# Attention whose inverse sums act on the results, and a last stage summed by identity products

**Trace summary.** One profiled execution on the slowest core, in us unless ns is written; L12 is line 12 of the kernel. 1 busy time (PEld: TensorE's weight loads), 2 busy tenths in 40 slices (PEclk: granted clock), 3 DMA queues, 4 the chain that ended last, 5 costly groups with the idle time before them and its releaser, 6 DMA issues.

```text
span 1594.7 us, 22574 instructions
## 1 busy us (share of the span) xinstructions
PE 1308.4 (82%) x7672; PEld 758.0 (48%) x7673; DVE 558.7 (35%) x1167; ACT 308.0 (19%) x760; POOL 195.8 (12%) x208
## 2 busy tenths in 40 slices
PE   2999998899999899999996399979787578698700
PEld 2545556667777656666674243334333233243300
DVE  3260026667766423333333601112211111122157
ACT  0111133444444301111121011111111011011100
POOL 1050000000000000000000111101111111010048
PEclk9999996799999999999996599989999799799855
DMA  9311020000002140100045339999989999999472
GB/s 343 122 67 53 0 51 1 1 1 1 2 1 54 56 156 0 40 27 28 27 165 222 147 134 401 397 346 391 395 326 407 393 385 399 356 382 396 147 282 92
DMA packets 88388, 286.86 MB, mean 180 GB/s; under 512 B 16257, under 2 KB 18689, under 8 KB 87201
## 3 DMA queue, kind: packets, MB, share of 16 engines
q1 hardware_dynamic: 73824, 264.84, 43.6%
q0 software_dynamic: 9504, 16.80, 2.9%
q10 hardware_dynamic: 4896, 2.71, 0.6%
HBM read 271.34 MB, written 29.88 MB: 189 GB/s over the span
## 4 chain that ended last, share of the span: by engine, by line
PE 77%; issue 8%; DVE 7%; POOL 2%; ACTq 2%; ACT 2%; DMA 1%; POOLq 0%; DVEq 0%; SPq 0%
PE psS L1572 12%; PE psS L1422 11%; PE psS L1287 7%; PE psS L1633 6%; PE psS L1551 5%; PE psT L1367 5%; PE psS L1339 4%; PE psM L1484 4%; PE psS L1616 2%; PE psT L1534 2%; PE psS L1564 2%; PE psS L1327 2%; PE psM L1386 2%; PE psS L1344 2%; PE psT L1217 2%
## 5 line engine op out<-in xcount | busy, mean ns | idle before, releaser
L1572 PE MATMUL psS<-w_gu,xgT 128*64 128x512 f32 x832 | 196.7, 627 | 33.3 <-issue 33.2
L504 POOL TENSOR_TENSOR rstd<-var,neghalf 128x1 f32<-128x1 f32 x32 | 46.5, 1453 | 731.9 <-DVE var L837 731.9
L1572 PEld LDWEIGHTS psS<-w_gu,xgT 128*64 128x64 f32 x832 | 60.9, 144 | 153.7 <-issue 153.7
L1367 PE MATMUL psT<-diag,prob 128*128 128x128 f32 (+1 forms) x816 | 114.8, 288 | 16.9 <-DVE diag L951 8.7
L1367 PEld LDWEIGHTS psT<-diag,prob 128*128 128x128 f32 (+1 forms) x816 | 103.3, 191 | 40.0 <-DVE diag L951 25.5
L1422 PE MATMUL psS<-w_o,yT 128*128 128x512 f32 x256 | 113.8, 600 | 3.7 <-DMA w_o<-in_w_o 3.7
L1287 PE MATMUL psS<-hT,w_in_sb 128*128 128x512 f32 x256 | 112.7, 601 | 1.5 <-ACT hT L632 1.5
L1633 PE MATMUL psS<-w_dn,actT 128*64 128x512 f32 x416 | 96.5, 599 | 1.2 <-issue 1.2
L1551 PE MATMUL psS<-w_gu,xgT 128*32 128x256 f32 x1152 | 79.2, 424 | 22.1 <-issue 22.1
L1287 PEld LDWEIGHTS psS<-hT,w_in_sb 128*128 128x128 f32 x256 | 49.2, 193 | 62.5 <-issue 60.5
L1339 PE MATMUL psS<-kcat,qcat 96*128 96x512 f32 (+3 forms) x192 | 78.7, 520 | 0.0
(11 more groups left out here) (303 smaller groups left out, 1852.2 us busy)
## 6 DMA issues: line engine op xcount, KB each, us to landing
w_gu<-in_w_gate_up SPq DMA_DIRECT2D x66, 2048.0 KB, 22.3
w_dn<-in_w_down SPq DMA_DIRECT2D x33, 2048.0 KB, 15.9
h_scratch<-hring SPq DMA_DIRECT2D x16, 512.0 KB, 4.4
pair<-expert_rows_scratch SPq DMA_DIRECT2D x8, 1024.0 KB, 12.5
hring<-h_scratch SPq DMA_DIRECT2D x12, 512.0 KB, 4.7
hring<-in_x SPq DMA_DIRECT2D x8, 512.0 KB, 8.9
w_in_sb<-in_w_in SPq DMA_DIRECT2D x1, 2560.0 KB, 25.5
w_mk_sb<-in_w_mk SPq DMA_DIRECT2D x1, 2048.0 KB, 15.6
```

What stands on the lines that cost most here:

```text
L504: nc.gpsimd.tensor_tensor(rstd[:, n:n + 1], var[:, n:n + 1], neghalf[:, 0:1], ALU.pow).then_inc(rstd_ready, 1)
L1367: ins = mm(psT[0:keys, n % 2, i * P:(i + 1) * P], block_, diag[:, m % 2, d, :], start=True, stop=True)
L1572: ins = mm(bank(2 + c)[c * HALF_P:(c + 1) * HALF_P, :], xgT[s][:, k, 0:HALF_P], w_gu[w][:, k, c * 512:(c + 1) * 512], start=(k == 0), stop ...
```

**Old kernel.**

| | us |
|---|---|
| measured, median of 3 (lowest, highest) | 1595.81 (1589.73, 1598.59) |
| the profiled execution's own time | 1596.53 |
| its span | 1594.7 |
| TensorE busy | 1308.4 (82%) |
| VectorE busy | 558.7 (35%) |
| ScalarE busy | 308.0 (19%) |
| GpSimd busy | 195.8 (12%) |

**Computes.**

```python
def mla_attention(...):            # 8 heads, blocks of 128 queries, 64 + 32 wide
    q_pe, k_pe = apply_rope(q_pe, cos, sin), apply_rope(k_rope, cos, sin)
    ...
        s = (q_nope @ k_nope.T + q_pe @ k_pe.T) * scale      # keys 0 to end of the block
        p = softmax(where(mask, s, -inf), axis=-1)
        outs.append(p @ v[:, :end])
...
def swa_sink_attention(...):       # 8 heads, 2 kv heads, band of 128, one sink per head
    p = softmax(concatenate([s, sink], axis=-1), axis=-1)[..., :-1]
    o = p @ vb
...
def reference(...):
    h = layer_norm(x, ln_in_g, ln_in_b)
    h = layer_norm(ALPHA * h + hybrid_mixer(h, ...), ln1_g, ln1_b)
    h = layer_norm(ALPHA * h + memory_cross_attention(h, mem, ...), ln2_g, ln2_b)
    h = layer_norm(ALPHA * h + hierarchical_moe(h, ...), ln3_g, ln3_b)   # two expert rows a token
    return h
```

**Change tried.** In the attention stage the probabilities are turned as they are, by plain transpositions. The inverse sums of all 8 heads of a result are taken at once, spread over PSUM by 8 small matmuls, copied to SBUF by ScalarE and multiplied onto the results by VectorE. Both results lie in one PSUM bank. A latent unit takes four heads in tiles 0 and 1, two in tiles 2 and 3, one in tiles 4 to 7. The key holds its rotary part twice, so that the query's products with cosine and sine are kept side by side (one VectorE operation in place of three) and the score matmul, 128 deep in place of 96, adds them. In the last stage TensorE adds the two expert rows in PSUM by products with the identity; VectorE adds the residual, takes the statistics and forms deviation times gain; ScalarE multiplies by the inverse deviation; GpSimd adds the bias. The diff, cut to its core:

```diff
+def heads_in(j):
+
+    return 4 if j < 2 else 2 if j < 4 else 1
...
-        for h in range(MLA_HEADS):
+        for h in range(0, MLA_HEADS, heads_in(j)):
...
+def closes_pair(u):
+
+    kind, j, h = u
+    return (kind == "m" and heads_in(j) > 1) or h % 2 == 1
+
+
+N_WEIGHED, WEIGHED_BY = 0, {}
+for u in SOFTMAXED:
+    WEIGHED_BY[u] = N_WEIGHED + 1
+    N_WEIGHED += closes_pair(u)
...
-        results = psM[0:MLA_V, :], psN[MLA_V:P, :]
+        results = psM[0:MLA_V, :], psM[MLA_V:P, :]
+
+        def result_no(u):
+            return 2 * u[1] + (u[0] == "m")
...
-            for t in range(NT + 2):
+            for t in range(NT + 1):
                 if t < NT:
-                    pool.wait_ge(first_added, t + 1)
-                    nc.gpsimd.tensor_tensor(h2_at(t), h2_at(t), pair[t][:, 1, :], ALU.add).then_inc(both_added, 1)
-                if 0 <= t - 1 < NT:
-                    rsqrt_of_variance(("out", t - 1))
-                if t - 2 >= 0:
-                    pool.wait_ge(scaled, t - 1)
-                    nc.gpsimd.tensor_tensor(h2_at(t - 2), h2_at(t - 2), gb3[:, 1, :], ALU.add).then_inc(out_ready, 1)
+                    rsqrt_of_variance(("out", t))
+                if t:
+                    pool.wait_ge(scaled, t)
+                    nc.gpsimd.tensor_tensor(h2_at(t - 1), h2_at(t - 1), gb3[:, 1, :], ALU.add).then_inc(out_ready, 1)
...
-                    w = (j + 1) * P
-                    nc.scalar.activation(prob[m % 3][:, 0:w], psS[:, n % 2, 0:w], ACT.Exp, bias=neg_max[:, m % 4, 0:1],
-                                         accum_out=sums_m[:, j % 2, h:h + 1]).then_inc(s_free[n % 2], 1)
+                    w, nh = (j + 1) * P, heads_in(j)
+                    for i in range(nh):
+                        ins = nc.scalar.activation(prob[m % 3][:, i * w:(i + 1) * w], psS[:, n % 2, i * (D // nh):i * (D // nh) + w], ACT.Exp,
+                                                   bias=neg_max[:, m % 4, i:i + 1], accum_out=sums_m[:, j % 2, h + i:h + i + 1])
+                    ins.then_inc(s_free[n % 2], 1)
...
-            def evac_result(u):
-
-                kind, j, h = u
-                actq.wait_ge(pv_full, N_SOFT[u] // 2 + 1)
-                tok = slice(j * P, (j + 1) * P)
-                chunks = slice(0, 4) if kind == "m" else slice(4, 8)
-                nc.scalar.copy(yT[0:MLA_V, chunks, tok], four(results[0]))
-                nc.scalar.copy(yT[MLA_V:P, chunks, tok], four(results[1])).then_inc(y_ready, 1)
...
+                    actq.wait_ge(ri_full, result_no(UNITS[t - 3]) + 1)
+                    nc.scalar.copy(spread[:, :], psN[:, :]).then_inc(spread_ready, 1)
...
+            for t in range(NT):
+                n = LN_NO["out", t]
+                actq.wait_ge(centred, t + 1)
+                actq.wait_ge(rstd_ready, n + 1)
+                nc.scalar.activation(h2_at(t), h2_at(t), ACT.Copy, scale=rstd[:, n:n + 1]).then_inc(scaled, 1)
...
-                    cos, sin = (cs[x, j * P:(j + 1) * P].unsqueeze(1).to_broadcast([ROPE, 4, P]) for x in (slice(NOPE, QK), slice(QK, P)))
-                    ps = psS[:, n % 2, 0:512]
-                    dst = qcat[NOPE:QK, j % 2, 4 * h:4 * h + 4, :]
-                    V.tensor_tensor(dst, four(ps[NOPE:QK, :]), cos, ALU.mult)
-                    settle(V.tensor_tensor(four(ps[QK:P, :]), four(ps[QK:P, :]), sin, ALU.mult))
-                    V.tensor_tensor(dst, dst, four(ps[QK:P, :]), ALU.add).then_inc(rope_read, 1)
+                    turns = cs[NOPE:P, j * P:(j + 1) * P].unsqueeze(1).to_broadcast([2 * ROPE, 4, P])
+                    V.tensor_tensor(qcat[NOPE:P, j % 2, 4 * h:4 * h + 4, :], four(psS[NOPE:P, n % 2, 0:512]), turns,
+                                    ALU.mult).then_inc(s_free[n % 2], 1)
...
-            def diagonals(u):
+            def one_over_sums(u):
 
                 kind, j, h = u
-                n, m = N_SCORE[u], N_SOFT[u]
+                r = rinv[:, result_no(u) % 2, :]
                 if kind == "m":
+                    n = N_SCORE[u]
                     dve.wait_ge(s_free[n % 2], n // 2 + 1)
-                    settle(V.reciprocal(rinv[:, 0:1], sums_m[:, j % 2, h:h + 1]))
+                    V.reciprocal(r, sums_m[:, j % 2, :]).then_inc(rinv_ready, 1)
                 else:
-                    dve.wait_ge(p_ready, 2 * j + h + 1)
-                    hs = slice(h * GQ, (h + 1) * GQ)
-                    settle(V.tensor_tensor(rinv[:, 0:GQ], sums_s[:, j % 2, hs], sink_e[:, j % 2, hs], ALU.add))
-                    settle(V.reciprocal(rinv[:, 0:GQ], rinv[:, 0:GQ]))
-                if m >= 2:
-                    prev = SOFTMAXED[m - 2]
-                    dve.wait_ge(t_full, CHUNK_NO[prev, chunks_of(prev) - 1] + 1)
-                for i in range(GQ if kind == "s" else 1):
-                    ins = V.tensor_scalar(diag[:, m % 2, i, :], ident[:, :], rinv[:, i:i + 1], None, ALU.mult)
-                ins.then_inc(diag_ready, 1)
-                dve.wait_ge(diag_ready, m + 1)
+                    dve.wait_ge(p_ready, 2 * j + 2)
+                    settle(V.tensor_tensor(r, sums_s[:, j % 2, :], sink_e[:, j % 2, :], ALU.add))
+                    V.reciprocal(r, r).then_inc(rinv_ready, 1)
+
+            def normalised(u):
+
+                kind, j, h = u
+                dve.wait_ge(spread_ready, result_no(u) + 1)
+                dve.wait_ge(pv_full, WEIGHED_BY[u])
+                chunks = slice(0, 4) if kind == "m" else slice(4, 8)
+                V.tensor_tensor(yT[:, chunks, j * P:(j + 1) * P], four(psM[:, :]), four(spread[:, :]), ALU.mult).then_inc(y_ready, 1)
...
-            for t in range(NT + 2):
-                if t < NT:
-                    dve.wait_ge(ld_pair[t], 16)
-                    if t == 4:
-                        dve.wait_ge(ld_h2_last, 64)
-                    V.scalar_tensor_tensor(h2_at(t), h2_at(t), ALPHA, pair[t][:, 0, :], ALU.mult, ALU.add).then_inc(first_added, 1)
-                if 0 <= t - 1 < NT:
-                    n = LN_NO["out", t - 1]
-                    r = n % 2
-                    dve.wait_ge(both_added, t)
-                    V.bn_stats(stats[:, r, 0, :], h2_at(t - 1)[:, 0:512])
-                    settle(V.bn_stats(stats[:, r, 1, :], h2_at(t - 1)[:, 512:D]))
-                    settle(V.bn_aggr(mv[:, r, :], stats[:, r, :, :]))
-                    V.tensor_scalar(var[:, n:n + 1], mv[:, r, 1:2], LN_EPS, None, ALU.add).then_inc(var_ready, 1)
-                if t - 2 >= 0:
-                    n = LN_NO["out", t - 2]
-                    h = h2_at(t - 2)
-                    dve.wait_ge(rstd_ready, n + 1)
-                    settle(V.tensor_scalar(h, h, mv[:, n % 2, 0:1], rstd[:, n:n + 1], ALU.subtract, ALU.mult))
-                    V.tensor_tensor(h, h, g_psum, ALU.mult).then_inc(scaled, 1)
+            for t in range(NT):
+                n = LN_NO["out", t]
+                r, h = n % 2, h2_at(t)
+                if t == 4:
+                    dve.wait_ge(ld_h2_last, 64)
+                dve.wait_ge(pair_summed, t + 1)
+                V.scalar_tensor_tensor(h, h, ALPHA, psS[:, t % 2, :], ALU.mult, ALU.add).then_inc(added, 1)
+                dve.wait_ge(added, t + 1)
+                V.bn_stats(stats[:, r, 0, :], h[:, 0:512])
+                settle(V.bn_stats(stats[:, r, 1, :], h[:, 512:D]))
+                settle(V.bn_aggr(mv[:, r, :], stats[:, r, :, :]))
+                V.tensor_scalar(var[:, n:n + 1], mv[:, r, 1:2], LN_EPS, None, ALU.add).then_inc(var_ready, 1)
+                V.scalar_tensor_tensor(h, h, mv[:, r, 0:1], g_psum, ALU.subtract, ALU.mult).then_inc(centred, 1)
...
+                    for i in range(nh):
+                        for c in range(0, w, 512):
+                            e = min(w, c + 512)
+                            ins = mm(ps[:, i * (D // nh) + c:i * (D // nh) + e], qcat[:, j % 2, h + i, :], kcat[:, h + i, c:e], start=True, stop=True)
...
-                pe.wait_ge(diag_ready, m + 1)
+                if kind == "m":
+                    pe.wait_ge(s_free[N_SCORE[u] % 2], N_SCORE[u] // 2 + 1)
+                else:
+                    pe.wait_ge(p_ready, 2 * j + h + 1)
...
-                    for i, (block_, d) in enumerate(blocks):
-                        ins = mm(psT[0:keys, n % 2, i * P:(i + 1) * P], block_, diag[:, m % 2, d, :], start=True, stop=True)
+                    for i, block_ in enumerate(blocks):
+                        ins = T(psT[0:keys, n % 2, i * P:(i + 1) * P], block_, ident[:, :])
...
+                if kind == "m" and heads_in(j) > 1:
+                    for i in range(0, heads_in(j), 2):
+                        for k in range(j + 1):
+                            for b in range(2):
+                                g = h + i + b
+                                ins = mm(results[b][:, g // 2 * P:(g // 2 + 1) * P], vmla[:, k, g * MLA_V:(g + 1) * MLA_V],
+                                         probT[m % 4][:, (i + b) * (j + 1) + k, :], start=(k == 0), stop=(k == j))
...
```

(129 more changed lines are left out.)

**Effect.** The edit saved 2.9% of the run time.

The changed kernel takes 1550.6 us (median of 4; 1546.3 to 1553.0) against 1597.2 us for the kernel before in the same comparison: ratio 0.9705, 95% interval 0.9653 to 0.9757. It is 47 us faster; 27 were forecast, and the time lies 1.4 us under the stated range.

What follows compares the result with a forecast made beforehand. It took TensorE's waits on the per-head chain to bound early attention, and VectorE and GpSimd trading each tile twice the last stage: 1596 - 14 - 13 = about 1569 us, range 1552 to 1585.

Steps and rivals of the forecast that it cites:

- The number of transpositions stays, and turning the blocks is given no gain: Attention: the change keeps the transposition count, and no term of the sum prices the turning of the blocks.
- The small products that spread the inverse sums add 8 us: Attention: 16 spreads of 8 small matmuls, at 0.125 us a pair, add about 8 us, half in the late part.
- The early part of attention gives back 14 us net, most of its idle time and some of the low clock: Attention, 240 to 380 us: most of 17 us idle and some low clock return, less 4 us: about 14 net.
- The expert stage keeps its length and only starts earlier: Expert stage, between attention and the last stage: its length should stay the same, with only an earlier start.
- The last stage gives 13 us: Last stage: eight tiles save 18 us; about 5 go back for first sum and longer last chain: 13 net.

**Why the prediction was wrong.**

The direction was right, the size was not: 27 us were forecast and 47 came. The main cause of the measured gain is one that the prediction counted as nothing: the transposition instruction takes half the records of the product that it replaces (a record is one MATMUL line of the trace). Taking that one thing back cost 31 us, set against the 47 of the whole change. A second miss goes the other way: the new last stage starts late and takes 11 us back.

**The number of transpositions stays, and turning the blocks is given no gain.** This step failed, and it is the largest. The number of blocks stays at 408, but an f32 product with a diagonal is two records on TensorE and a transposition instruction is one: 816 records and 114.8 us busy became 408 and 59.6 us. With identity products put back in place of the transpositions, and nothing else, the changed kernel took 1581.3 us in place of 1550.6: 31 us of the gain. In the traces 26 us of this lie in attention (301.9 against 275.8 us, and that stretch varied by 6 us between traces of the same code) and 10 in the middle, which is not changed; why is open. With one head in every latent unit the same swap was worth 35 us. In the kernel before, the transposition alone, with the diagonals still made but not applied, shortened attention from 331.8 to 306.4 us in one trace. The Trainium skill says in Perfetto Trace Analysis, section Transposes, that a logical transposition should be issued as a transpose and not as a standard matmul. The trace agrees: 408 records and 59.6 us against 816 and 114.8.

**The small products that spread the inverse sums add 8 us.** The same slip: 216 records of result products, 27.0 us in one half of the columns, were read as 216 products, where they are 108. With 108 the same sum gives 16 us. The 128 small products are 256 records and keep TensorE busy for 17.5 us.

**The early part of attention gives back 14 us net, most of its idle time and some of the low clock.** The direction was right and the term too small. The whole changed attention brings 58 us (with the old last stage behind it, 1539.5 us against 1597.2); less the 31 us of the transpositions, 27 us remain for the inverse sums off the chain, the shorter rotary part and the grouped heads, with the 17.5 us of the spreads already paid from it. Grouping alone is 15 us (1565.9 us with one head in every latent unit). Of the idle time only the trace with identity products shows what was forecast: TensorE is idle 12.1 us of the attention stretch there, against 29.1 before. In the changed kernel it is idle 27.4 us, since with half the work of turning it waits for its partners again. The prediction counted on some of the low clock, and more of it came: from 228 to 360 us the granted clock was 0.82 before, 0.91 to 0.97 in three traces with the changed attention, and 1.00 with identity products. How the 12 us that are left beside grouping divide between the inverse sums and the rotary part was not measured.

**The expert stage keeps its length and only starts earlier.** Roughly right: from the first product of the output projection to the last scatter it took 965 us before and 958 after, and between 957 and 971 in the traces of the other kernels that share its routing. The two with identity products are the longest, 968 and 971 us. No reason for this spread was tested.

**The last stage gives 13 us.** This step failed, with the wrong sign: the new last stage costs 11 us (1550.6 against 1539.5 with the old one). What it says of the stage itself held: 4.07 us a tile were measured where 4.3 were forecast, and 6.55 before; with TensorE there in time the new stage is 11 us faster than the old one (1528.4 against 1539.5 us). What it missed is when TensorE can begin. TensorE had no part in the last stage before, so nobody saw that it comes late out of its expert loop. 33 items are worked in rounds of six, and for each of the three that are missing it loads the item's kind and tests and jumps over 13 conditional bodies; that is most of the 41.7 us between its last expert product and its first identity product, and 26.5 us of them lie behind the landing of the first pair. With three items of each round under one common condition the kernel took 1528.4 us, 22 us less, and the stage ran from last scatter to end in 60.6 us, against 86.2 with the walk and 71.2 in the kernel before. Ten transfers of instructions, 0.16 MB, fall into the walk, and as many into the same 42 us of the kernel before. The Trainium skill, in Runtime: NRT & Kernel Launch, section Instruction fetch mechanics, says that a taken branch whose target is outside the loaded window forces a fetch before execution goes on. The ten transfers do not contradict that, but the rows do not say for which engine they are, and no run here separates waiting for instructions, working through the branches and loading the items' kinds.

So two steps missed in opposite directions, +31 us that were not counted and -24 us (13 forecast, -11 measured) that were; a third, right in kind, was 13 us too small. Together they are the error of 20 us; the third is found by subtraction, so that the sum comes out is no proof of it.

**What to carry to other kernels.**

Count a group's records against the blocks that the source asks for before pricing an edit by its "xcount": in f32 a product was two records here and a transposition one, so a scaling that rides on a transposing product costs the second record. Here it paid to scale the smaller result later, though the products that spread the inverse sums took 17.5 us. Before giving a job at the end to an engine that was idle there, ask where its instruction stream stands: time marked "issue" behind its last useful instruction may be a walk through skipped conditional bodies, and one common condition around them can be worth more than the job. When an engine's work is halved while a chain beside it is kept, part of the gain turns into waiting, so both should be changed together: with the transposition alone, in the kernel before, TensorE was busy 46 us less in attention and idle 21 us more.

**What the runs showed of the hardware that was not expected.**

An f32 product with 128 columns and a transposition of a 128 x 128 block have the same record of 272 to 275 ns, but the product has two.

A body that is skipped on TensorE is not free. Behind its last expert product the changed kernel spent 41.7 us on 39 skipped bodies, the loads between them and the loop's end. With the 39 left by one branch at most 15.2 us were spent there. That makes 0.7 to 1.1 us for each, an estimate from these two numbers.

VectorE's addition of a 128 x 1024 tile took 1.21 to 1.22 us in every tile when its second operand lay in PSUM, also while GpSimd was adding beside it. With both operands in SBUF, in the kernel before, it took 1.22 us for the first tile, before GpSimd had begun, and 2.11 us in each of the last four, while GpSimd worked.
